# Newton step of the norms' reciprocal roots: five VectorE operations rewritten as three, four as three in the prologue

### What is the reference?

```python
def rmsnorm(x, g):
    xf = x.astype(jnp.float32)
    y = xf * lax.rsqrt(jnp.mean(xf * xf, axis=-1, keepdims=True) + EPS)
    return (y * g.astype(jnp.float32)).astype(x.dtype)
```

### What was edited?

In `rms` of DVE's stream five operations become three. `scalar_tensor_tensor` computes `(in0 op0 scalar) op1 in1` in one instruction. The first now gives 0.5/D times the square of `rT`; the second (`TR` minus D times EPS) times that, which is minus half of (mean square plus EPS) times the square of `rT`; the third (that plus 1.5) times `rT`. The tile `newt` is no longer written by DVE. Every operation still waits for the one before it. In the prologue's Newton step the factor -0.5 moves into the first product and the addition of 1.5 into the last one, so that four operations on 128x2 values become three.

```diff
@@ -960,12 +960,12 @@
             def rms(e):
 
                 dve.wait_ge(r_guess, e + 1)
-                link(nc.vector.tensor_tensor(sqn, rT[:], rT[:], ALU.mult))
-                link(nc.vector.tensor_scalar(newt, TR[:], -1.0 / D, EPS, ALU.mult, ALU.add))
-                link(nc.vector.tensor_tensor(sqn, sqn, newt, ALU.mult))
-                link(nc.vector.tensor_scalar(sqn, sqn, -0.5, 1.5, ALU.mult, ALU.add))
-                ins = nc.vector.tensor_tensor(rT[:], rT[:], sqn, ALU.mult)
-                ins.then_inc(r_ready, 1)
+                link(nc.vector.scalar_tensor_tensor(out=sqn, in0=rT[:], scalar=0.5 / D, in1=rT[:], op0=ALU.mult,
+                                                    op1=ALU.mult))
+                link(nc.vector.scalar_tensor_tensor(out=sqn, in0=TR[:], scalar=-D * EPS, in1=sqn, op0=ALU.add,
+                                                    op1=ALU.mult))
+                nc.vector.scalar_tensor_tensor(out=rT[:], in0=sqn, scalar=1.5, in1=rT[:], op0=ALU.add,
+                                               op1=ALU.mult).then_inc(r_ready, 1)
                 dve.wait_ge(r_ready, e + 1)
 
             def v_low(iv, dst, hi, src):
@@ -980,10 +980,11 @@
             link(nc.vector.tensor_scalar(st[:, 4:6], st[:, 0:2], 1.0 / D, EPS, ALU.mult, ALU.add))
             nc.vector.memset(st[:, 201:202], 0.0).then_inc(m_var, 1)
             dve.wait_ge(m_exp, 1)
-            link(nc.vector.tensor_tensor(st[:, 0:2], st[:, 6:8], st[:, 6:8], ALU.mult))
+            link(nc.vector.scalar_tensor_tensor(out=st[:, 0:2], in0=st[:, 6:8], scalar=-0.5, in1=st[:, 6:8], op0=ALU.mult,
+                                                op1=ALU.mult))
             link(nc.vector.tensor_tensor(st[:, 0:2], st[:, 0:2], st[:, 4:6], ALU.mult))
-            link(nc.vector.tensor_scalar(st[:, 0:2], st[:, 0:2], -0.5, 1.5, ALU.mult, ALU.add))
-            nc.vector.tensor_tensor(st[:, 6:8], st[:, 6:8], st[:, 0:2], ALU.mult).then_inc(m_newton, 1)
+            nc.vector.scalar_tensor_tensor(out=st[:, 6:8], in0=st[:, 0:2], scalar=1.5, in1=st[:, 6:8], op0=ALU.add,
+                                           op1=ALU.mult).then_inc(m_newton, 1)
             dve.wait_ge(m_newton, 1)
             nc.vector.tensor_scalar(m_nat[:, 0, :], m_nat[:, 0, :], st[:, 6:7], None, ALU.mult).then_inc(m_norm, 1)
```

### What did one profiled run look like?

The page is one execution under the profiler, slowest core; times in us unless marked ns, Lnnn a source line. Parts: engine busy times, 40 slices in busy tenths (PEclk is TensorE's granted clock), DMA queues, the critical chain, the costliest instruction groups (busy, mean ns, idle before and its releaser), DMA issues.

```text
span 1225.6 us, 17117 instructions
## 1 busy us (share of the span) xinstructions
PE 1201.9 (98%) x6023; PEld 997.8 (81%) x6023; DVE 796.6 (65%) x1244; ACT 555.7 (45%) x923; POOL 114.6 (9%) x137
## 2 busy tenths in 40 slices
PE   6999999999999999999999999999999999999997
PEld 5888888887888888888887887888788888888886
DVE  5676666767777777742257767877777777774226
ACT  7555666645444444432245553535444444342122
POOL 3202344423000000000011000002000000000000
PEclk9999999999999999999999999999999999999999
DMA  7422121112332332322241222222333333333451
GB/s 233 148 70 57 52 65 52 53 52 86 103 102 86 103 103 86 102 103 86 103 138 42 62 70 70 70 69 73 100 93 96 95 93 103 101 105 114 130 133 71
DMA packets 176388, 112.50 MB, mean 92 GB/s; under 512 B 20110, under 2 KB 168014, under 8 KB 176334
## 3 DMA queue, kind: packets, MB, share of 16 engines
q1 hardware_dynamic: 175936, 111.62, 30.3%
q10 hardware_dynamic: 398, 0.16, 0.1%
HBM read 107.58 MB, written 2.10 MB: 89 GB/s over the span
## 4 chain that ended last, share of the span: by engine, by line
PE 93%; DVE 4%; ACT 2%; issue 1%; DMA 0%; ACTq 0%; DVEq 0%
PE bank L1434 19%; PE bank L1436 18%; PE bank L1435 18%; PE bank L1739 8%; PE bank L1768 8%; PE bank L1684 2%; PE bank L1752 2%; PE bank L1781 2%; PE bank L1662 1%; PE bank L1610 1%; PE bank L1612 1%; PE bank L1702 1%; PE bank L1611 1%; PE bank L1634 1%; DVE w_lo L950 1%; PE bank L1635 1%
## 5 line engine op out<-in xcount | busy, mean ns | idle before, releaser
L1434 PE MATMUL bank<-y_hi,w_hi 128*128 128x512 f32 x928 | 365.0, 393 | 0.7 <-DVE af L1190 0.4
L1436 PE MATMUL bank<-y_hi,w_lo 128*128 128x512 f32 x928 | 361.6, 390 | 0.0
L1435 PE MATMUL bank<-y_lo,w_hi 128*128 128x512 f32 x928 | 361.5, 390 | 0.0
L950 DVE TENSOR_TENSOR w_lo<-raw,w_hi 128x1024 fp32r<-128x1024 f32 x186 | 228.3, 1228 | 165.5 <-ACT w_hi L609 162.7
L609 ACT ACTIVATE w_hi<-raw 128x1024 fp32r<-128x1024 f32 x186 | 196.5, 1057 | 273.8 <-PE bank L1436 128.2
L1434 PEld LDWEIGHTS bank<-y_hi,w_hi 128*128 128x128 f32 x928 | 174.2, 188 | 38.8 <-issue 1.6
L1436 PEld LDWEIGHTS bank<-y_hi,w_lo 128*128 128x128 f32 x928 | 174.2, 188 | 36.8
L1435 PEld LDWEIGHTS bank<-y_lo,w_hi 128*128 128x128 f32 x928 | 174.3, 188 | 35.8 <-issue 1.0
L1739 PE MATMUL bank<-ar,w_hi 128*128 (+1 forms) x288 | 88.6, 389 | 0.0
L807 ACT ACTIVATE af<-af,conv 128x512 f32<-128x512 f32 x88 | 63.0, 716 | 37.4 <-DVE af L1190 37.2
L1768 PE MATMUL bank<-w_hi,ar 128*128 128x512 f32 x288 | 77.0, 389 | 0.0
(11 more groups left out here) (210 smaller groups left out, 1615.1 us busy)
## 6 DMA issues: line engine op xcount, KB each, us to landing
raw<-in_a_ffn_up SPq DMA_DIRECT2D x44, 512.0 KB, 3.7
raw<-in_b_ffn_up SPq DMA_DIRECT2D x44, 512.0 KB, 3.7
raw<-in_a_ffn_down SPq DMA_DIRECT2D x22, 512.0 KB, 3.2
raw<-in_b_ffn_down SPq DMA_DIRECT2D x22, 512.0 KB, 3.7
raw<-in_a_w_in SPq DMA_DIRECT2D x20, 512.0 KB, 3.7
raw<-in_w_kv_shared SPq DMA_DIRECT2D x12, 512.0 KB, 3.7
raw<-in_a_w_out SPq DMA_DIRECT2D x8, 512.0 KB, 3.4
raw<-in_b_w_in SPq DMA_DIRECT2D x8, 512.0 KB, 3.8
```

Source lines behind the costliest of these rows:

```text
L950: nc.vector.tensor_tensor(w_lo[:, m % SPLIT, :], raw[:, m % RAW, :], w_hi[:, m % SPLIT, :].bitcast(F32), ALU.subtract).then_inc(lo_done, 1)
L1434: mm(bank, w[0], y[0][:, k, :], start=(k == 0), stop=False)
L1435: mm(bank, w[0], y[1][:, k, :], start=False, stop=False)
L1436: last = mm(bank, w[1], y[0][:, k, :], start=False, stop=(k == KT - 1))
```

### How fast was the old version?

| | us |
|---|---|
| median of three runs | 1227.54 |
| lowest, highest | 1227.29, 1227.57 |
| the profiled execution's own time | 1227.42 |
| span of its profile, first to last instruction | 1225.6 |

### What happened to the run time?

Run time stayed within half a per cent, down by 0.18%.

The changed kernel takes 1225.38 us (median of 20 runs, 1225.03 to 1225.95) against 1227.60 of the kernel before (median of 20). The ratio is 0.9982, 95% interval [0.9975, 0.9989]: 2.2 us or 0.18% less. (One of the 20 runs of the kernel before took 1338.57 us, far from all others; the medians do not move by it.) The profiled execution's span is 1223.7 us where it was 1225.6. Lines behind the prologue's step have a number higher by one in the new kernel: 1190 is 1191, 1049 is 1050, 1434 to 1436 are 1435 to 1437.

The account below looks back on a forecast made before the run. PE bounds the kernel, late at four norms because of VectorE. Closing stalls of 2 x 0.52 and 2 x 0.50, 2.0 us, takes the median 1227.54 to 1225.5 us; the 8-in-10 range is 1224.7 to 1226.4.

Parts of the forecast that it names:

- What bounds the kernel: Whole span: PE, busy 98%, is late because of VectorE at four evictions behind Newton steps and hardly anywhere else.
- The sum of 2.0 us: PE behind the four norms' Newton steps: stalls of 2 x 0.52 and 2 x 0.50 us close, 2.0 us together.
- 0.69 us for a fused operation: Newton step of the norms: each of three fused operations takes 0.69 us, 0.73 with handover; eviction starts 1.18 us earlier.
- The slack of 0.74 to 0.80: PE's third tile at a norm: its bank would be free 0.74 to 0.80 us before PE needs it.
- The prologue at nothing: Prologue's Newton step: loses one instruction of about 0.16 us, costed at nothing because ACT comes to its scaling later.
- The cover that was named: Prologue: ACT is in its weight split from 9.36 to 10.33, so the step could end 1.2 us later unnoticed.
- The signs to look for: Changed kernel's profile: fused operations of 0.68 to 0.75 us, no PE waits at norms, span shorter by about 2.0.
- that fusing saves nothing: Rival, Newton steps: a fused operation costs its two parts, three of 1.12 us; stalls stay, 1227.5 us; chance 0.03.
- The loop's entry: Rival, norms 1 and 3: entry into the tile loop may keep half of each stall; 1226.5 us; chance 0.08.
- The stalls in layer B's attention: Rival, layer B's attention: PE's stalls behind DVE shrink too, such as one of 0.8; 1224.7 us; chance 0.07.
- The slower rival: Rival, Newton steps: fused operations above 1.08 us delay evictions; at 1.785 us each, 8.3 us more, 1235.8; chance 0.03.

Follow-up runs that it names:

- the norms alone: Changed kernel with the old prologue step, so the fused step stands in all four norms and nothing else changes; 1225.53 us, ratio 0.9983.
- the prologue alone: Kernel before with the rewritten step only in the prologue, the four norms keeping five operations; timed twice, 1228.02 us (ratio 1.0003) and 1227.83 us (1.0000).

### Why was the prediction right?

It said 1225.5 us in 1224.7 to 1226.4; 1225.38 was measured. That the two agree to 0.1 us is in part luck, since the time outside the span alone differs by up to 0.4 us between kernels. By its steps:

- **What bounds the kernel**: PE, late at four points because of VectorE. Right for these four: two norms at a time give 1.0 us each, and removing the step altogether gives nothing more. But "hardly anywhere else in the span" was too much: PE's waits name VectorE at seven other places, with 3.6 us of idle time together against 1.0 at the norms. Three lie in the first 50 us, such as `PE bank L1485 <- DVE bm L973: 1.0, 1, 1.0`, and four in layer B's attention. The forecast took nothing from them, and all seven are still there in the changed kernel.
- **The sum of 2.0 us** from four stalls of 0.50 to 0.52. The medians show 2.2, the norms alone 2.0, the spans of both 2.1 to 2.2, all inside what the runs can resolve.
- **0.69 us for a fused operation**, taken from line 1049. Measured 0.691 to 0.693; the step got 1.20 us shorter at norm 1 (3.37 to 2.17) where 1.18 was reckoned.
- **The slack of 0.74 to 0.80.** One more operation (0.725) uses it up, with 0.2 us lost over four norms by PE's starts (0.3 in the medians); two more overshoot the old step, and each norm then loses 0.24 to 0.27 more than before, about as much as the step is longer (0.26).
- **The prologue at nothing.** The cover that was named, ScalarE's weight split, is there in all three profiles with the new step that are read above, that of the changed kernel and the two of the prologue alone. By the spans nothing over some 0.2 us is left.
- **The signs to look for.** One missed as it was put: norms 1, 2 and 3 were to start 0.5, 1.0 and 1.5 us earlier and started 0.24, 0.76 and 1.35 earlier, because this execution's prologue ended 0.29 later. From norm 0 on the shifts are 0.53, 1.05 and 1.64. The prediction had taken the prologue as fixed to the tenth of a microsecond, and it isn't.

Of the rivals: that fusing saves nothing is refuted by 0.69 us. The first half of the Trainium skill's advice ("VectorE: DVE Perf Modes", section "Rules for kernel authors") would have spoken against this change, the second half, to cut the number of operations, is what the trace bears out: three operations of 0.69 us instead of five, 2.17 us instead of 3.37. The loop's entry costs nothing that can be seen: the border into it at norm 1 takes 0.23 us. The stalls in layer B's attention stayed. The slower rival's condition is real but was not met: its price came from an operation that GpSimd held, and no addition is under way during the steps.

### What carries over to other kernels?

A busy share of 98% does not say that nothing else matters: look for the few places where the bounding engine waits, and take their price from the starts of its instructions, not from its idle time, which the overlap of matmuls makes smaller. A shorter chain is worth the stall behind it and no more; measure the slack that it leaves by lengthening it again, and see whether that slack lets the bounding engine be relieved too. Price an operation by a row of the same form, and ask of an outlier which other engine ran beside it.

### What did the runs show of the hardware?

- A VectorE operation with both tensors in SBUF that starts well inside a GpSimd addition is held until shortly (0.15 us) before the addition's recorded end: 0.69 became 1.52 us, 1.23 became 1.88. Started 0.05 us ahead of the addition, or 0.13 before its end, it took 0.69, and with one tensor in PSUM 0.69 inside it. The Trainium skill says in "SBUF — State Buffer", section "Who interferes with whom", that an instruction with two SBUF inputs contends with a GpSimd instruction that reads SBUF, and that the order of issue decides which one blocks. For VectorE the trace agrees: 1.52 us behind an addition, 0.69 ahead of one. That GpSimd is blocked in the other order is not shown: an addition that started 0.05 us behind a VectorE operation took 1.54 us, and one that started 0.21 behind took 1.38. The hold also fits the 1.785 us of line 956, which started at 291.74, inside the addition from 291.53 to 292.96.
- A second arithmetic step with an immediate added nothing to a VectorE operation on 128x512 float32: 0.692 us for the product alone, 0.691 to 0.693 for the fused form. With a scalar column it is 0.75.
- The landing of the prologue's small transfers differed by half a microsecond between two executions of the same kernel (first transpose at 8.69 and 9.19), and the rest moved with it: the first operation of norm 0 from 54.44 to 54.92, the span from 1225.6 to 1226.0.
